# Two neighbouring VectorE jobs change places in the norm between two stages

## What was changed

In the norm, after the scaling of block 2, VectorE makes the activations' low half of block 1 before, and no longer after, the low halves of the weight units up to `end`, the first unit of the next stage. The other engines' programs are as they were.

```diff
                 if i == 1:
                     self.low_v(v, 0)
                 if i == 2:
+                    self.low_v(v, 1)
                     c.lo(v, self.end)
-                    self.low_v(v, 1)
         if self.kind:
             c.lo(v, self.end + 2)
             self.low_v(v, 2)
```

## The computation

```python
def layer_norm(x, g, b):
    mu = jnp.mean(xf, axis=-1, keepdims=True)
    var = jnp.mean(jnp.square(xf - mu), axis=-1, keepdims=True)
    return ((xf - mu) * lax.rsqrt(var + LN_EPS) * g + b).astype(x.dtype)
...
x = layer_norm(ALPHA * x + 0.5 * swiglu(x, ffn_w_in[l, 0], ffn_w_out[l, 0]), ln_g[l, 0], ln_b[l, 0])
...
def rms_norm(x, gain):
    y = xf * lax.rsqrt(jnp.mean(xf * xf, axis=-1, keepdims=True) + RMS_EPS)
    return (y * gain.astype(jnp.float32)).astype(x.dtype)
```

## Where the time went without the edit

| | before |
|---|---|
| time, median of 3 (us) | 3434.8 (3434.44 to 3435.27) |
| profiled execution, its own time / its span (us) | 3431.93 / 3430.1 |
| TensorE matmul busy | 3316.1 us, 97% |
| VectorE busy | 1482.5 us, 43% |
| ScalarE busy | 1163.7 us, 34% |
| GpSimd busy | 138.0 us, 4% |
| granted TensorE clock, mean | 0.992 |

### Profiler output for the unedited kernel

How to read it: one execution, slowest core, us unless ns; L and a number is a source line. 1 busy time by engine, 2 the same in 40 slices (tenths; PEclk the granted TensorE clock), 3 DMA queues, 4 the chain that set the end, 5 groups by cost and what they waited for, 6 DMA issues and landing times. The chain is left out here.

```text
span 3430.1 us, 44912 instructions
## 1 busy us (share of the span) xinstructions
PE 3316.1 (97%) x18818; PEld 2744.9 (80%) x18818; DVE 1482.5 (43%) x2319; ACT 1163.7 (34%) x1955; POOL 138.0 (4%) x144
## 2 busy tenths in 40 slices
PE   9999999999999999989999888999999989999999
PEld 7888888888888888768888666778888766788887
DVE  3332544533253325335332565654332566553332
ACT  3231344222222222552222344443232344442221
POOL 0000111000000001000000100100000000000000
PEclk9999999999999999999999999999999999999999
DMA  4333222233323332112233221113323311123332
GB/s 173 99 97 112 90 75 84 83 98 99 111 86 96 95 103 96 55 52 86 99 97 112 75 92 56 33 68 99 97 94 107 103 56 56 39 86 99 98 103 70
DMA packets 88905, 302.52 MB, mean 88 GB/s; under 512 B 9536, under 2 KB 14912, under 8 KB 88704
## 3 DMA queue, kind: packets, MB, share of 16 engines
q1 hardware_dynamic: 88704, 299.64, 26.5%
HBM read 297.38 MB, written 2.23 MB: 87 GB/s over the span
## 5 line engine op out<-in xcount | busy, mean ns | idle before, releaser
L231 PE MATMUL ps<-xh,whi 128*128 128x512 f32 (+1 forms) x2664 | 1005.1, 377 | 23.2 <-DVE xl L506 11.2
L232 PE MATMUL ps<-xl,whi 128*128 128x512 f32 (+1 forms) x2664 | 992.5, 373 | 0.0
L233 PE MATMUL ps<-xh,wlo 128*128 128x512 f32 (+1 forms) x2664 | 992.4, 373 | 0.0
L212 DVE TENSOR_TENSOR wlo<-raw,whi 128x1024 fp32r<-128x1024 f32 x535 | 649.1, 1236 | 637.4 <-ACT whi L204 636.9
L204 ACT ACTIVATE whi<-raw 128x1024 fp32r<-128x1024 f32 x535 | 547.9, 1050 | 503.8 <-PE ps L357 475.2
L231 PEld LDWEIGHTS ps<-xh,whi 128*128 128x128 f32 x2664 | 503.7, 189 | 129.8 <-issue 22.7
L233 PEld LDWEIGHTS ps<-xh,wlo 128*128 128x128 f32 x2664 | 503.9, 189 | 87.3
L232 PEld LDWEIGHTS ps<-xl,whi 128*128 128x128 f32 x2664 | 504.1, 189 | 84.5 <-issue 1.0
L709 DVE TENSOR_TENSOR tmp<-tmp,ps 128x512 f32<-128x512 f32 x132 | 90.8, 688 | 803.1 <-ACT tmp L694 741.7
L356 PE MATMUL ps<-wlo,hh 128*128 128x512 f32 x1056 | 415.9, 394 | 0.0
L355 PE MATMUL ps<-whi,hh 128*128 128x512 f32 x1056 | 415.4, 393 | 0.0
(11 more groups left out here) (313 smaller groups left out, 3323.4 us busy)
## 6 DMA issues: line engine op xcount, KB each, us to landing
raw<-in_w SPq DMA_DIRECT2D x535, 512.0 KB, 3.3
rows<-in_row SPq DMA_DIRECT2D x15, 512.0 KB, 4.6
xr<-in_xt SPq DMA_DIRECT2D x4, 512.0 KB, 6.8
xr<-in_x SPq DMA_DIRECT2D x1, 2048.0 KB, 7.9
mn<-bounds SPq DMA_DIRECT2D x8, 256.0 KB, 4.8
out<-tmp SPq DMA_DIRECT2D x4, 256.0 KB, 3.0
out<-rows SPq DMA_DIRECT2D x4, 256.0 KB, 2.3
ntb<-in_tab SPq DMA_DIRECT2D x2, 320.0 KB, 3.6
```

The source lines that it names most:

```text
L212: v.tensor_tensor(self.wlo[u % NW][:, :], self.raw[u % NRAW][:, :], f32(self.whi[u % NW][:, :]), SUB).then_inc(*self.up("wlo", u))
L231: t.matmul(out, wh, xh, start=first, stop=False)
L232: t.matmul(out, wh, xl, start=False, stop=False)
L233: return t.matmul(out, wl, xh, start=False, stop=last)
```

## Timing with the edit

The kernel needs nearly the same time, 0.29% less.

The changed kernel takes 3423.55 us, the median of 7 runs (3421.37 to 3429.3), against 3434.44 us for the kernel before (7 runs, 3431.69 to 3435.27): ratio 0.9971, 95% interval 0.9962 to 0.9980. That is 10.9 us less; 4.9 us less were forecast.

A forecast was written before the change was run, and what follows sets the result against it. Where the change acts, TensorE was taken to be held by VectorE. From 3434.8 us, 5.2 us off at five LayerNorms and 0.3 us back at three RMS norms gave 3429.9 us, range 3427.8 to 3433.5.

The forecast's parts named there:

- the RMS norms: Three norms where VectorE waits for the high half: TensorE slips 0.1 to 0.4 us, taken as 3 x 0.1 = 0.3 us.
- what is stretched and what is not: First feed-forward stage's end: beside GpSimd's addition, activation half still about 1.27 us; weight half alone 1.21, not 2.33 us.
- nothing of it is given back: After each plain LayerNorm, VectorE's whole later chain moves up as much as TensorE's start, about 1.05 us.
- The norm that makes two normalisations at once: In this norm both jobs lie behind GpSimd's work, so their order is neutral.
- the sum: Whole kernel: 3434.8 - 5.2 + 0.3 = 3429.9 us.
- five shortened waits: TensorE's waits at five plain LayerNorms, 11.2 us together, each about 1.05 us less: 5 x 1.05 = 5.2 us.

## Afterwards

### Why the prediction missed: the waits were right, the clock was left out

**The main cause.** Two VectorE jobs stood in this order: the low half of a weight unit, then the low half of a block's activations. GpSimd's addition ran beside the first, which reads two SBUF operands: 2.33 us in place of 1.21. The change puts the activation low half, which reads PSUM and one SBUF operand, beside the addition, where it takes 1.27 us as ever. TensorE's gap at each of five LayerNorms falls by 1.03 us, 5.1 us in all. The shorter gaps then spared falls of TensorE's granted clock to its half level, which brought about as much again. Together, less 0.9 us at the RMS norms, they make the measured 10.9 us (9.7 us when both were run again beside the experiments). With the old order kept and only GpSimd's addition held back until the weight half was made, the kernel took 3421.9 us; with the new order kept and TensorE's gaps made long again, 3435.5 us, against 3424.8 us for the changed kernel on the same chip.

**Right: what is stretched and what is not.** The prediction said that the activation low half is not slowed by GpSimd and that the weight low half, once alone, takes 1.21 us, about 1.05 us less per LayerNorm. Measured: 1.27 us, two weight halves in 2.34 us, and 1.03 us at each of five.

**Right: nothing of it is given back.** The prediction expected VectorE's later work to move up by as much. The matmuls behind each LayerNorm keep their 1.03 us. The norm that makes two normalisations at once, called neutral, moved by about 0.1 us.

**Mis-sized, small: the RMS norms.** There no addition of GpSimd runs, and the turned order only delays the weight half. The prediction took them at 0.1 us each, with 0.4 us as the most. They cost 0.3 us each, 0.9 us in all, since TensorE finished its old stage with no spare time there and the weight half now ends last. With the new order in the LayerNorms alone the three steps were gone from the trace; the medians (3424.5 against 3424.8 us) don't resolve them.

**The step that failed: the sum had no term for the clock.** It took the time as the old time less five shortened waits plus the RMS norms, 3429.9 us, at an unchanged clock. The table counts, in one profiled execution each, the falls at the five LayerNorm gaps; the mean clock is that of all executions, the lower level counting as one half.

| kernel | the five gaps, sum (us) | falls at them | mean clock (executions) | time, median (us) |
|---|---|---|---|---|
| before | 11.24 | 2 of 5 | 0.9916 (18) | 3434.4 |
| new order, TensorE starts late | 11.63 | 4 of 5 | 0.9915 (11) | 3435.5 |
| changed | 6.16 | 0 of 5 | 0.9929 (7) | 3423.6 |
| changed, again | 6.18 | 0 of 5 | 0.9930 (7) | 3424.8 |
| old order, GpSimd's addition held back | 5.74 | 0 of 5 | 0.9934 (5) | 3421.9 |
| new order in the LayerNorms alone | 6.18 | 0 of 5 | 0.9930 (6) | 3424.5 |

The two kernels with long gaps have a mean clock of 0.9915 or 0.9916, the four with short gaps 0.9929 to 0.9934, in either group with both orders of the two jobs. A fall moved the matmuls behind it by 1.5 us, and six of the ten long gaps had one: 5 x 0.6 x 1.5 = 4.5 us, an estimate from these counts. The executions as a whole give the same. An estimate from their spans and mean clocks: the changed kernel's mean span, run again, is 9.5 us below that of the kernel before on the same chip, 4.7 us of it from waits (5.1 less 0.9 at the RMS norms would be 4.2) and 4.8 us from the clock. Lengthening the gaps in the changed kernel cost 10.4 us in the mean, 5.0 us in waits and 5.4 us in clock. Each part is good to some 0.7 us. In the first pair of measurements the gain was 10.9 us, and the scatter between executions of one kernel there (3421.4 to 3429.3 us) covers the difference. In the first pair of traces 0.6 us of the difference arises in the first 32 us, before any norm; the second profiled execution of the changed kernel has not got it, so it is no part of the gain.

The signs were in the trace of before. Its mean clock of 0.992 and the two falls at 1363.3 and 1571.5 us, each right behind one of the very gaps that were to shrink, were there to be read:

```profile
1359.70 0.40 PE L357 MATMUL ps<-whi,hl 128*128 128x512 f32 x1
1361.98 0.39 PE L231 MATMUL ps<-xh,whi 128*128 128x256 f32 x1 [1.88 <-DVE xl L506]
...
1363.14 0.29 PE L231 MATMUL ps<-xh,whi 128*128 128x256 f32 x1
1363.26 0.38 PE L232 MATMUL ps<-xl,whi 128*128 128x256 f32 x1
1363.44 0.42 PE L233 MATMUL ps<-xh,wlo 128*128 128x256 f32 x1
1363.65 0.41 PE L231 MATMUL ps<-xh,whi 128*128 128x256 f32 x1
```

This is TensorE's timeline in the kernel before. The matmul takes 0.28 us until 1363.1 and 0.41 us from 1363.4, and the starts go from 0.12 to 0.21 us apart: half the clock, 1.2 in place of 2.4 GHz, little over a microsecond after the wait ended. The range, 3427.8 to 3433.5 us, left no room for a second effect of the same size as the first.

What stays open is the rule by which the clock falls. The length of the last gap alone does not decide: before, the gap of 2.78 us at 627.6 us had no fall and one of 1.88 us had. Elsewhere in the changed kernel, falls stand behind waits of 1.67 us (at 1502.1) and 1.69 us (at 2122.1), shorter than the 1.80 us that had none. That longer gaps at these five places cost clock is shown; how much a given gap costs is not.

### What to carry to other kernels

When VectorE and GpSimd overlap, look at what VectorE reads. Put the job with a PSUM operand beside GpSimd's work and the job with two SBUF operands outside it, or hold GpSimd back if its result isn't urgent; here the one took 3424.8 us and the other 3421.9 us side by side, with ranges that overlap. A job that takes longer than usual in one recurring place is the sign. And when a change shortens TensorE's gaps by a microsecond in a kernel that is otherwise kept busy, look in the windows behind those gaps for a lower granted clock, and price its falls beside the wait: here they about doubled the gain. Compare mean clocks over several executions, since single ones with the same gaps had from 41.0 to 51.2 us at half clock.

### What the hardware showed that was not expected

- Short gaps were enough: the clock fell to half behind gaps of 1.88 us (before) and 1.95 us (new order, TensorE starting late), for 3.4 us each time; in the first case TensorE had been busy for all of the 10 us from 1350 to 1360.
- The stretch is no fixed factor. Where the addition had 1.24 us left as the weight half began (370.15 to 371.39 us, before), the half took 1.12 us longer than its 1.21; where 0.30 us were left (372.37 to 372.67 us, addition held back), 0.17 us longer. In both it is 0.12 or 0.13 us less than what was left of the addition.
- The stretch goes both ways. GpSimd's addition took 1.62 us where VectorE's two-operand scaling was still running as it started, and 1.27 us where it ran beside the activation low half.
- The norm that makes two normalisations at once has a larger stretch, which no order of these two jobs touches. There GpSimd runs small multiplications beside two of VectorE's scalings. The two together take 0.88 us at the next block and 4.33 us here before the change, 4.25 us after; that GpSimd is the cause was not tested. VectorE's timeline in the changed kernel:

```profile
1937.57 4.25 DVE L497 TENSOR_SCALAR tmp<-xr,st 128x512 f32<-128x512 f32 x2
1941.74 2.15 DVE L510 SCALAR_TENSOR_TENSOR xl<-ps,vc,xh 128x128 fp32r<-128x128 f32 x8
1943.81 2.34 DVE L212 TENSOR_TENSOR wlo<-raw,whi 128x1024 fp32r<-128x1024 f32 x2
```

TensorE waits 13.6 us behind this chain, the longest wait of the kernel.
